# The norms between projection and feed-forward of an eight-core diffusion backbone: pieces of 2, 2 and 4 chunks over three banks, and projections finished half by half

## Chip, cores and metric

One Trainium2 chip, all 8 cores in one launch. The metric is the device time in microseconds of the slowest core. Each core computes the output of 64 of the 512 latent tokens; nothing is exchanged between cores.

## What is computed

Two layers over 512 tokens of 1024 values, one sample, all in fp32. Cut to what matters here:

```python
h = h + 0.5 * m[2] * swiglu(modulate(rms_norm(h), m[0], m[1]), w_ff_in[i, 0], w_ff_out[i, 0])
a = modulate(rms_norm(h), m[3], m[4])          # modulate: a * (1 + scale) + shift
y = fourier_mix(a, ...) if i == 0 else conformer_conv(a, ...)
h = h + m[5] * y
h = h + 0.5 * m[8] * swiglu(modulate(rms_norm(h), m[6], m[7]), w_ff_in[i, 1], w_ff_out[i, 1])
```

swiglu takes (silu(g) * u) @ w_out with g, u of width 2816; conformer_conv is a product to 2048 columns, a gate, a convolution of 31 taps along the tokens, a layer norm, silu and a product. The context tokens that the reference also carries do not reach the output of this depth.

## The kernel before, in words

**Exact products by parts.** A matrix is rounded to a high part (ScalarE, fp32r) and the rest is its low part (VectorE); a product of two fp32 matrices is three products: high by high, high by low part of the weights, low part of the activations by high.

**Two stages.** Up to about 410 us (stage A) a core computes the first feed-forward and the Fourier mixing with the tokens on the free axis. The change does not touch it. In stage B the core holds `h_loc`, a window of 96 tokens (64 own and 16 on either side) on partitions, 1024 values each. The activations, turned so that channels lie on partitions (8 chunks of 128 channels, 96 tokens each, `x_hi` and `x_lo`), are held in TensorE and the weights are streamed past them, 512 columns an instruction.

**Units.** The weights of stage B come in 116 units of 128 x 2048 (1 MB) in the order of use: 4 of fnet_out, feed-forward B (FF_B), feed-forward C (FF_C), 8 of conv_in, 4 of conv_out, feed-forward D (FF_D). A feed-forward has 11 steps of 256 gate and 256 up columns; step i has two "up" units, (i, 0) for chunks 0 to 3 and (i, 1) for chunks 4 to 7, and one "down" unit. The order is up 0, up 1, then up i, down i-2. SyncE issues the transfers in this order, each when its raw slot (9 to 14 of them) is free, which for nearly all is when VectorE has made the low part of an earlier unit (`s_unit`). The high part of a unit (`unit_hi_to`, L810) waits for the landing and for one of five sets of high and low parts, thus for the use of the unit five back (`s_used`). The low part (`unit_lo_to`, L1166) follows. The calls of the two give on each engine, by a written order, how many units are made before which other step. Four units are used whole, as fp32.

**A seam.** There are four norms of h_loc, r = 0 to 3: after fnet_out ahead of FF_B, after FF_B ahead of FF_C, after FF_C ahead of conv_in, after conv_out ahead of FF_D. Each runs so:
- `project` (TensorE) adds a unit into two banks of 512 columns, first all of half 0, then all of half 1. In the last unit the end of half 0 gives `s_proj`.
- `update(r)` (VectorE, L1458, L1461) multiplies a half by the gate row and adds it to h_loc, twice.
- `norm` on ScalarE loads the table of Sqrt, squares each half with a sum (L998), takes the root (L1002) and loads the next table; on VectorE it adds eps (L1493), takes the reciprocal (L1496) and multiplies the halves by it (L1499).
- `turn_normed` (TensorE) fills the wait with the gate row of the next update (`gate_row`, L1866) and with products that nobody reads (`keep_busy`, L1925), and turns the eight chunks into two banks (L1942).
- VectorE scales and shifts four chunks at a time (L1466, L1473), ScalarE rounds them to x_hi (L1012, L1009), VectorE makes the rest x_lo (L1479, L1486).
- `stream_up` starts when x_hi of four chunks is there. ScalarE then copies the gate row (`copy_row`, L974) and goes on with units.

In FF_D the 64 own tokens' high and low parts stand side by side in 128 columns (`x_pair`), so two products do for a chunk, but the first ones need the low part too (`own_up`). In the conv_in stage `conv_gates` on ScalarE copies the rows of a step (L1059), makes units, and applies the sigmoid (L1066); VectorE combines (L1564) and multiplies by taps (L1583).

The unit counts around a seam are these calls of the kernel before:

```python
            unit_hi_to(INDEX[("up", FF_B, 2, 0)])      # ScalarE, ahead of the first norm
                unit_hi_to(ahead_of(last, 4))          # ScalarE, end of window_ff
                unit_lo_to(ahead_of(last, 2))          # VectorE, end of window_ff
            unit_hi_to(INDEX[("up", FF_D, 1, 1)])      # ScalarE, ahead of the last norm
```

Of the kernel before, what the change touches and what calls it, by code (L numbers as in the profile page):

```python
# [29 lines left out]
P = 128  # L30
# [89 lines left out]
def hybrid_backbone(nc, x_pairs, c, head_pairs, ring_pairs, w_mod_first, first_halves, first_units, units, dft_tables, columns, out):  # L120
# [98 lines left out]
    LN_X = 3  # L219
    OWN_SPLITS = 2 * LN_X + 1  # L220
# [9 lines left out]
    with ctx:  # L230
# [79 lines left out]
        square_sums = sb2("square_sums", [P, 2])  # L310
# [95 lines left out]
        def halves(n):  # L406
            return slice(n * HALF_D, (n + 1) * HALF_D)

# [98 lines left out]
        s_h_loc = sem("h_loc_half_updated")  # L507
# [4 lines left out]
        s_n = sem("normed_half_ready")  # L512
        s_n_turned = sem("normed_half_turned")
        s_mod_scaled = sem("scaled_half_ready")
        s_mod_full = sem("modulated_half_ready")
        s_x_hi = sem("x_hi_half_ready")
        s_x = sem("x_half_ready")
# [81 lines left out]
        def _(sp):  # L599
# [90 lines left out]
            for half in range(2):  # L690

                sp.wait_ge(s_h_loc, 2 * 4 + half + 1)
                sp.dma_start(out[:, halves(half)], h_loc[0:OWN, halves(half)]).then_inc(s_out, 16)
# [3 lines left out]
        def _(pool):  # L697
# [34 lines left out]
            pool.wait_ge(s_n, 2 * 3)  # L732
# [3 lines left out]
        def _(act):  # L736
# [251 lines left out]
            unit_hi_to(INDEX[("up", FF_B, 2, 0)])  # L988


            def norm(r, x, next_func, own=False):

                load_table(ACT.Sqrt)
                for half in range(2):
                    act.wait_ge(s_h_loc, 2 * r + half + 1)

                    squares = x_split[:].rearrange("p a k n -> p (a k n)") if own else scratch_n
                    act.activation(squares[0:WIN, halves(half)], h_loc[0:WIN, halves(half)], ACT.Square,  # L998
                                   accum_out=square_sums[0:WIN, half:half + 1]).then_inc(s_sums, 1)
                act.wait_ge(s_total, r + 1)  # L1000
                act.wait_ge(s_sums, 2 * r + 2)
                act.activation(win_std[0:WIN], square_sums[0:WIN, 1:2], ACT.Sqrt, bias=win_sum[0:WIN],  # L1002
                               scale=1.0 / D).then_inc(s_win_std, 1)
                load_table(next_func)
                for half in range(2):
                    full = scratch_t[:, 4 * half * WIN:4 * (half + 1) * WIN].rearrange("p (k n) -> p k n", k=4)
                    act.wait_ge(s_mod_full, 2 * x + half + 1)
                    if own:
                        act.activation(x_pair[:, 4 * half:4 * half + 4, 0:OWN], full[:, :, 0:OWN],  # L1009
                                       ACT.Copy).then_inc(s_x_hi, 1)  # L1010
                    else:
                        act.activation(x_hi[:, 4 * half:4 * half + 4], full, ACT.Copy).then_inc(s_x_hi, 1)  # L1012
# [11 lines left out]
            def window_ff(f):  # L1024
# [9 lines left out]
                unit_hi_to(ahead_of(last, 4))  # L1034
# [42 lines left out]
            norm(0, 0, ACT.Silu)  # L1077
            copy_row(1)
            window_ff(FF_B)
            norm(1, 1, ACT.Silu)  # L1080
            copy_row(2)
            window_ff(FF_C)
            norm(2, 2, ACT.Sigmoid)
# [3 lines left out]
            unit_hi_to(INDEX[("conv_in", 2, 1)])  # L1087
# [16 lines left out]
            for half in range(2):  # L1104
                at = slice(4 * half * OWN, 4 * (half + 1) * OWN)
                act.wait_ge(s_mod_full, 2 * LN_X + half + 1)
# [5 lines left out]
            unit_hi_to(INDEX[("up", FF_D, 1, 1)])  # L1112
            norm(3, LN_X + 1, ACT.Silu, own=True)
# [4 lines left out]
        def _(dve):  # L1118
# [38 lines left out]
            def unit_lo_to(u):  # L1157

                while split[0] <= min(u, len(NAMES) - 1):
# [6 lines left out]
                    dve.tensor_tensor(lo[:], whole_of(v)[:], hi[:].bitcast(F32), ALU.subtract).then_inc(s_unit, 1)  # L1166

# [261 lines left out]
            unit_lo_to(INDEX[("up", FF_B, 1, 0)])  # L1429


            def update_own():

                for half in range(2):
# [5 lines left out]
                    dve.wait_ge(s_scaled, 2 * 4 + half + 1)  # L1440
# [3 lines left out]
            def update(r):  # L1444

                row = CHANGE_ROWS[r]
                n = WIN
                if r == 3:
                    dve.wait_ge(s_bias_row, 1)
                    n = OWN  # L1450
# [870 lines left out]
```

## Time and profile before

| | |
|---|---|
| runs | 795.36, 795.87, 882.35 us, median 795.87 |
| profiled execution | 795.49 us, span 793.6 us on core 2 |
| other cores, span | 788.7 to 792.8 us |
| mean granted clock of TensorE | 0.997 to 1.000 |
| TensorE busy, span | 774.4 us, 98% |
| VectorE busy | 680.0 us, 86% |
| ScalarE busy | 401.0 us, 51% |
| moved by the transfers | 234.94 MB, mean 296 GB/s |

Busy time is the time in which an engine worked on an instruction, the span the time from the first to the last instruction of the core. A granted clock of 1.000 is TensorE at full speed. A row of a timeline gives the start in us from the start of the span, the duration in us, the engine, the line, the operation, what it wrote from what, the shape and how many were merged; in square brackets stand the idle time ahead of it and what ended it. A matmul's duration holds its passage through the array: the next one starts 0.23 us behind it, not 0.39.

### The profile page before, as it was taken

To read this page: it belongs to the slowest core of one execution; us is meant where nothing else is said; L and a number is where in the kernel's file an instruction comes from. 1 tells how busy PE (TensorE), PEld (TensorE's weight loads), DVE (VectorE), ACT (ScalarE), POOL (GpSimd) and SP (SyncE) were. 2 spreads that over 40 slices of the span, in tenths; PEclk is the share of its full clock that TensorE was granted. 3 is DMA by queue.
4 is the path that set the end of the run, shared out by engine and by line. 5 is a ranking of instruction groups with operands and counts; after the bars stand their busy time and mean duration, and the time that the engine had idled before them with its cause. 6 is when DMAs were issued, how large, how long until landed. Compare 5 with 4: busy or idle time off the path is not lost.

```text
span 793.6 us, 9307 instructions; the slowest of 8 cores (788.7 to 793.6 us)
## 1 busy us (share of the span) xinstructions
PE 774.4 (98%) x3690; PEld 598.9 (75%) x3690; DVE 680.0 (86%) x790; ACT 401.0 (51%) x437; POOL 18.5 (2%) x25
## 2 busy tenths in 40 slices
PE   7899999999999999999999999999999999899996
PEld 3588888888888888888897677676767668668784
DVE  3895989879879878988999988879988799989994
ACT  4644212312212321223578777777777754369982
POOL 0000000000000000000420000000000000100000
PEclk9999999999999999999999999999999999999998
DMA  8999999989998997979629899999999983279991
GB/s 266 346 339 346 319 344 343 345 278 308 340 317 299 330 342 248 336 255 331 230 75 317 288 326 347 344 342 323 344 343 346 318 298 125 107 247 346 346 346 53
DMA packets 33036, 234.94 MB, mean 296 GB/s; under 512 B 3681, under 2 KB 3809, under 8 KB 4962
## 3 DMA queue, kind: packets, MB, share of 16 engines
q1 hardware_dynamic: 32848, 234.11, 87.5%
q8 instruction: 29, 0.48, 0.2%
q10 hardware_dynamic: 146, 0.25, 0.2%
q14 instruction: 13, 0.11, 0.1%
HBM read 234.09 MB, written 0.26 MB: 295 GB/s over the span
## 4 chain that ended last, share of the span: by engine, by line
PE 86%; DVE 7%; DMA 5%; ACT 1%; issue 0%; POOL 0%; ACTq 0%; DVEq 0%
PE bank L1641 14%; PE bank L1642 14%; PE bank L1643 14%; PE bank L1993 6%; PE bank L1997 6%; PE bank L1994 6%; PE bank L1647 4%; PE bank L1649 4%; PE bank L1648 3%; DMA raw_unit<-units 3%; PE bank L2030 2%; PE bank L2031 2%; PE bank L1925 2%; DMA ring_blocks<-ring_pairs 2%; DVE ring_blocks L1137 1%; PE bank L1668 1%
## 5 line engine op out<-in xcount | busy, mean ns | idle before, releaser
L1166 DVE TENSOR_TENSOR set_lo<-raw_unit,set_hi 128x2048 fp32r<-128x2048 f32 x87 | 195.2, 2283 | 0.2 <-ACT set_hi L810 0.2
L810 ACT ACTIVATE set_hi<-raw_unit 128x2048 fp32r<-128x2048 f32 x87 | 165.1, 1913 | 28.0 <-PE bank L1649 14.0
L1137 DVE SCALAR_TENSOR_TENSOR ring_blocks<-ring_blocks,silu_b 128x1024 f32<-128x1024 f32 x136 | 161.3, 1218 | 4.2 <-DMA ring_blocks<-ring_pairs 4.2
L1641 PE MATMUL bank<-a_hi,w_hi 128*128 128x512 f32 x336 | 130.7, 389 | 0.0
L1642 PE MATMUL bank<-a_hi,w_lo 128*128 128x512 f32 x336 | 130.7, 389 | 0.0
L1643 PE MATMUL bank<-a_lo,w_hi 128*128 128x512 f32 x336 | 130.7, 389 | 0.0
L783 ACT ACTIVATE tmp_a<-bank 128x512 f32<-128x512 f32 x22 | 13.1, 597 | 144.3 <-PE bank L1643 144.3
L1993 PE MATMUL bank<-set_hi,x_split 128*96 128x512 f32 x208 | 82.5, 396 | 1.9 <-ACT x_split L1012 1.9
L1994 PE MATMUL bank<-set_lo,x_split 128*96 128x512 f32 x208 | 81.8, 393 | 0.0
L1133 DVE TENSOR_TENSOR w_lo<-raw_a,w_hi 128x2048 fp32r<-128x2048 f32 x31 | 70.9, 2286 | 5.1 <-ACT w_hi L762 5.1
L1641 PEld LDWEIGHTS bank<-a_hi,w_hi 128*128 128x128 f32 x336 | 63.1, 188 | 13.2
L1642 PEld LDWEIGHTS bank<-a_hi,w_lo 128*128 128x128 f32 x336 | 63.1, 188 | 13.0
L1643 PEld LDWEIGHTS bank<-a_lo,w_hi 128*128 128x128 f32 x336 | 63.1, 188 | 13.0
L1641 PE MATMUL bank<-p_hi,w_hi 128*128 128x512 f32 (+1 forms) x192 | 71.5, 372 | 0.1
L1642 PE MATMUL bank<-p_hi,w_lo 128*128 128x512 f32 (+1 forms) x192 | 71.3, 371 | 0.0
L1643 PE MATMUL bank<-p_lo,w_hi 128*128 128x512 f32 (+1 forms) x192 | 71.3, 371 | 0.0
L790 ACT ACTIVATE p_hi<-tmp_b 128x512 fp32r<-128x512 f32 x22 | 13.9, 632 | 91.7 <-PE bank L1643 71.2
L762 ACT ACTIVATE w_hi<-raw_a 128x2048 fp32r<-128x2048 f32 x31 | 58.5, 1904 | 0.0
L1997 PE MATMUL bank<-set_hi,x_split 128*96 128x512 f32 x208 | 56.6, 394 | 0.0
L1267 DVE SCALAR_TENSOR_TENSOR h<-bank,half_gate,h 128x512 f32<-128x512 f32 x48 | 35.5, 748 | 20.2 <-PE bank L1643 19.9
L1993 PEld LDWEIGHTS bank<-set_hi,x_split 128*96 128x96 f32 x208 | 33.5, 161 | 16.5 <-issue 2.4
L1997 PEld LDWEIGHTS bank<-set_hi,x_split 128*96 128x96 f32 x208 | 33.5, 161 | 14.3
(230 smaller groups left out, 1233.0 us busy)
## 6 DMA issues: line engine op xcount, KB each, us to landing
raw_unit<-units SPq DMA_DIRECT2D x90, 1024.0 KB, 12.9
ring_blocks<-ring_pairs SPq DMA_DIRECT2D x64, 1024.0 KB, 11.9
raw_a<-first_units SPq DMA_DIRECT2D x31, 1024.0 KB, 11.1
raw_unit_late<-units SPq DMA_DIRECT2D x10, 1024.0 KB, 13.8
gate_rows<-units SPq DMA_DIRECT2D x8, 1024.0 KB, 13.6
conv_memory<-units SPq DMA_DIRECT2D x7, 1024.0 KB, 14.1
ring_blocks<-head_pairs SPq DMA_DIRECT2D x4, 1024.0 KB, 24.5
h<-x_pairs SPq DMA_DIRECT2D x4, 512.0 KB, 8.0
```

The source lines that it names most:

```text
L762: act.activation(w_hi[n % W_BUFS][:].rearrange("p a n -> p (a n)"), raw_a[n % RAW_A][:], ACT.Copy).then_inc(w_hi_ready(n)[0], 1)
L810: act.activation(set_of(v)[0][:], whole_of(v)[:], ACT.Copy).then_inc(s_unit_hi, 1)
L1133: dve.tensor_tensor(lo, raw_a[n % RAW_A][:], hi.bitcast(F32), ALU.subtract).then_inc(w_ready(n)[0], 1)
L1137: dve.scalar_tensor_tensor(out=blk, in0=blk, scalar=1.0, in1=silu_b[:], op0=ALU.mult, op1=ALU.mult, accum_out=mod_dot[:, column:column + 1 ...
L1166: dve.tensor_tensor(lo[:], whole_of(v)[:], hi[:].bitcast(F32), ALU.subtract).then_inc(s_unit, 1)
L1267: dve.scalar_tensor_tensor(out=h[:, d], in0=ps[4 + d % 4][:], scalar=half_gate[:, 0, d:d + 1], in1=h[:, d], op0=ALU.mult, op1=ALU.add).the ...
L1641: pe.matmul(bank, wh, xh, start=start, stop=False, skip_group_check=True)
L1642: pe.matmul(bank, wl, xh, start=False, stop=False, skip_group_check=True)
L1643: return pe.matmul(bank, wh, xl, start=False, stop=stop, skip_group_check=True)
L1993: pe.matmul(bank[0:WIN, :], x_hi[:, kk], wh[:, at], start=kk == 0, stop=False, skip_group_check=True)
L1994: pe.matmul(bank[0:WIN, :], x_hi[:, kk], wl[:, at], start=False, stop=False, skip_group_check=True)
L1997: ins = pe.matmul(bank[0:WIN, :], x_lo[:, kk], wh[:, at], start=False, stop=kk == KD - 1, skip_group_check=True)
```

## The change

1. **Pieces.** The update, the squares and the sums of h_loc go by columns 0 to 511, 512 to 767 and 768 to 1023 (`PIECES`). The multiplication by the reciprocal goes by 0 to 255, 256 to 511 and 512 to 1023 (`N_PIECES`), which are 2, 2 and 4 chunks, turned into banks 4, 6 and 2.
2. **Modulation.** ScalarE makes x_hi straight from the bank, one chunk at a time, with scale and shift as columns (Identity). VectorE makes the full value of each chunk with a two-operand tensor_scalar, and x_lo over four chunks (in FF_D two) at a time. The table for the next function is loaded after the eight chunks.
3. **TensorE.** The whole gate row comes first, then 6 unread products, pieces 0 and 1, 0 or 1 unread products (6 in the last norm), then the first up products chunk by chunk, with piece 2 turned behind the second chunk. Their low parts follow at the end of both units.
4. **Last two units.** The last two units of a projection run half 0 of both, then half 1 of both.
5. **Low parts and order of units.** Between pieces 0 and 1 of an update VectorE makes half of a low part, and the other half after the norm. ScalarE rounds one unit fewer ahead of a norm, two fewer ahead of the first; VectorE one fewer ahead of the first and the last.

```diff
+    PIECES = [slice(0, HALF_D), slice(HALF_D, 3 * HALF_D // 2), slice(3 * HALF_D // 2, D)]
+    N_PIECES = [slice(0, D // 4), slice(D // 4, HALF_D), slice(HALF_D, D)]
+    PIECE_OF = [0, 0, 1, 1, 2, 2, 2, 2]
+    NORM_BANKS = (4, 6, 2)
...
@@ ScalarE
-            unit_hi_to(INDEX[("up", FF_B, 2, 0)])
+            unit_hi_to(INDEX[("up", FF_B, 1, 0)])
...
                 load_table(ACT.Sqrt)
...
+                for n, at in enumerate(PIECES):
+                    act.wait_ge(s_h_loc, 3 * r + n + 1)
...
+                    act.activation(squares[0:WIN], h_loc[0:WIN, at], ACT.Square,
+                                   accum_out=square_sums[0:WIN, n:n + 1]).then_inc(s_sums, 1)
...
+                for k in range(KD):
+                    act.wait_ge(s_n_turned, 3 * r + PIECE_OF[k] + 1)
+                    act.activation(x_pair[:, k, 0:OWN] if own else x_hi[:, k], turned_chunk(k, n), ACT.Identity,
+                                   bias=mod[:, layer, v * KD + k:v * KD + k + 1],
+                                   scale=mod[:, layer, (v + 1) * KD + k:(v + 1) * KD + k + 1]).then_inc(s_x_hi, 1)
                 load_table(next_func)
...
-                unit_hi_to(ahead_of(last, 4))
+                unit_hi_to(ahead_of(last, 3))
...
-            unit_hi_to(INDEX[("conv_in", 2, 1)])
+            unit_hi_to(INDEX[("conv_in", 2, 0)])
...
-            unit_hi_to(INDEX[("up", FF_D, 1, 1)])
+            unit_hi_to(INDEX[("up", FF_D, 1, 0)])
@@ VectorE
-            unit_lo_to(INDEX[("up", FF_B, 1, 0)])
+            unit_lo_to(INDEX[("up", FF_B, 0, 1)])
...
+                for n, at in enumerate(PIECES):
...
+                    if n == 0:
+                        unit_lo_half(0)
...
+                def full(first, last):
+                    n = OWN if own else WIN
+                    dve.wait_ge(s_x_hi, (LN_HI if own else KD * r) + last)
+                    for k in range(first, last):
+                        dve.tensor_scalar(full_chunk(k, n), turned_chunk(k, n),
+                                          mod[:, layer, (v + 1) * KD + k:(v + 1) * KD + k + 1],
+                                          mod[:, layer, v * KD + k:v * KD + k + 1], ALU.mult,
+                                          ALU.add).then_inc(s_x_full, 1)
...
+                for piece in range(3):
+                    normed(piece)
+                full(0, 2)
+                if own:
+                    lo(0, 2)
+                full(2, 4)
+                lo(2 if own else 0, 4)
+                full(4, KD)
+                if own:
+                    lo(4, 6)
+                    lo(6, KD)
                 else:
+                    lo(4, KD)
...
-            unit_lo_to(INDEX[("up", FF_D, 1, 0)])
+            unit_lo_to(INDEX[("up", FF_D, 0, 1)])
             update(3)
-            norm(3, LN_X + 1, 1, 6, own=True)
+            norm(3, 1, 6, own=True)
+            unit_lo_half(1)
@@ TensorE
+            def project_last(before, last, tiles, last_tiles, n, last_ready=None):
...
+                half_of(before, tiles, 0)
+                pe.wait_ge(s_unit, splits(last))
...
+                half_of(last, last_tiles, 0).then_inc(s_proj, 1)
+                half_of(before, tiles, 1).then_inc(s_used, 1)
+                half_of(last, last_tiles, 1).then_inc(s_used, 1)
...
+            def turn_and_first_ups(r, row, name, bank):
+
+                gate_row(row)
+                keep_busy(r, 6)
+                turn_piece(r, 0)
+                turn_piece(r, 1)
+                keep_busy(r, (0, 1, 1)[r])
+                us = [INDEX[name + (half,)] for half in range(2)]
+                for kk in range(KD):
+                    if kk % 4 == 0:
+                        pe.wait_ge(s_unit, splits(us[kk // 4]))
+                    pe.wait_ge(s_x_hi, KD * r + kk + 1)
+                    chunk_products(bank, us[kk // 4], kk)
+                    if kk == 1:
+                        turn_piece(r, 2)
+                for half in range(2):
+                    pe.wait_ge(s_x, 2 * r + half + 1)
+                    rest_products(bank, us[half], half)
...
+                        if i == 0 and k % 2 == 0:
+                            pe.wait_ge(s_x, LN_SPLIT + kk // 2 + 1)
+                        if i == 0 and kk == 2:
+                            turn_piece(3, 2)
...
-                keep_busy(3, 4)
+                gate_row(row)
+                keep_busy(3, 6)
+                turn_piece(3, 0)
+                turn_piece(3, 1)
+                keep_busy(3, 6)
```

## Rows read from the trace of the kernel before

**Rows 1.** The page's chain that ended last, by engine

```profile
PE 86%; DVE 7%; DMA 5%; ACT 1%; issue 0%; POOL 0%; ACTq 0%; DVEq 0%
```

**Rows 2.** Busy time by stretch: PE, PEld, DVE, ACT, POOL, clock, DMA

```profile
444.00:530.00 86.00, 86.00 (x387) 60.23 (x386) 73.57 (x53) 63.68 (x52) 0.00 (x0) 1.00 1.00 335
...
750.00:760.00 10.00, 10.00 (x49) 8.35 (x49) 10.00 (x8) 8.73 (x10) 0.00 (x0) 1.00 0.99 351
```

**Rows 3.** Timeline of the second norm

```profile
528.40 1.92 ACT L810 ACTIVATE set_hi<-raw_unit 128x2048 fp32r<-128x2048 f32 x1 [0.69 <-PE bank L1649]
...
530.47 0.39 PE L1648 MATMUL bank<-set_lo,pt_split 128*96 128x512 f32 x1
...
530.70 0.40 PE L1649 MATMUL bank<-set_hi,pt_split 128*96 128x512 f32 x1
...
531.20 0.69 DVE L1458 TENSOR_TENSOR scratch<-bank,gate_rows 96x512 f32<-96x512 f32 x1
...
532.65 0.63 ACT L998 ACTIVATE scratch<-h_loc 96x512 f32<-96x512 f32 x1 [0.20 <-DVE h_loc L1461]
...
533.46 0.30 ACT L1002 ACTIVATE win_std<-square_sums,win_sum 96x1 f32<-96x1 f32 x1
...
533.99 0.88 DVE L1499 TENSOR_SCALAR scratch<-h_loc,win_rstd 96x512 f32<-96x512 f32 x2
...
534.52 0.95 PE L1942 MATMUL bank<-ident,scratch 96*128 96x96 f32 x8
...
535.11 0.56 DVE L1466 TENSOR_TENSOR scratch<-bank,mod 128x384 f32<-128x384 f32 x1 [0.25 <-PE bank L1942]
...
536.96 0.45 PE L1993 MATMUL bank<-set_hi,x_split 128*96 128x512 f32 x1 [0.62 <-ACT x_split L1012]
...
538.34 1.06 ACT L974 ACTIVATE gate_rows<-bank 96x512 f32<-96x512 f32 x2
```

**Rows 4.** Timeline of the first norm

```profile
430.53 1.92 ACT L810 ACTIVATE set_hi<-raw_unit 128x2048 fp32r<-128x2048 f32 x1 [0.87 <-PE bank L1649]
...
433.86 0.29 ACT L1002 ACTIVATE win_std<-square_sums,win_sum 96x1 f32<-96x1 f32 x1
...
437.36 0.45 PE L1993 MATMUL bank<-set_hi,x_split 128*96 128x512 f32 x1 [0.62 <-ACT x_split L1012]
```

**Rows 5.** Groups of ScalarE and VectorE by shape: count, busy us, mean ns, idle before

```profile
L772 ACT ACTIVATE tmp_c<-normed_in_a,mod 128x512 f32<-128x512 f32 x8 | 6.4, 802 | 0.0
...
L742 ACT ACT_TABLE_LOAD x12 | 15.4, 1283 | 0.2
...
L1520 DVE TENSOR_TENSOR gated_t<-silu_t,bank 96x256 f32<-96x256 f32 x22 | 9.2, 416 | 19.8 <-ACT silu_t L1017 19.8
```

**Rows 6.** Timeline of the convolution's start and middle

```profile
642.51 0.58 ACT L1059 ACTIVATE conv_in_rows<-bank 96x512 f32<-96x512 f32 x1
...
647.36 0.53 DVE L1564 SCALAR_TENSOR_TENSOR conv_memory<-bank,cols,gate_sig 128x96 f32<-128x96 f32 x2
...
671.24 2.16 DVE L1583 TENSOR_TENSOR gate_rows<-conv_memory,cols 128x1920 f32<-128x1920 f32 x1 [1.61 <-PE bank L2123]
```

**Rows 7.** Timeline of the fourth norm

```profile
702.43 0.40 PE L1649 MATMUL bank<-set_hi,x_split 128*64 128x512 f32 x1
...
709.64 0.47 PE L2030 MATMUL bank<-set_hi,x_split 128*128 128x512 f32 x1
...
710.78 2.28 DVE L1166 TENSOR_TENSOR set_lo<-raw_unit,set_hi 128x2048 fp32r<-128x2048 f32 x1
```

**Rows 8.** Tail: timeline, and the clock as in rows 2

```profile
771.82 1.92 ACT L810 ACTIVATE set_hi<-raw_unit 128x2048 fp32r<-128x2048 f32 x1 [1.34 <-DMA raw_unit<-units]
...
774.41 0.29 DVE L1547 TENSOR_TENSOR gated_t<-silu_t,bank 128x128 f32<-128x128 f32 x1 [1.61 <-ACT silu_t L1046]
...
777.25 0.47 PE L2030 MATMUL bank<-set_hi,pt_split 128*128 128x512 f32 x1 [1.44 <-DVE pt_split L1554]
...
778.00:779.00 1.00, 1.00 (x3) 0.78 (x3) 1.00 (x1) 0.00 (x0) 0.00 (x0) 0.50 0.00 0
```

**Rows 9.** The page's DMA issues: count, KB each, median us to landing

```profile
raw_unit<-units SPq DMA_DIRECT2D x90, 1024.0 KB, 12.9
```

More of the change, by code:

```diff
@@ L987, in _, with norm @@
             f_hi(1)
-            unit_hi_to(INDEX[("up", FF_B, 2, 0)])
-            def norm(r, x, next_func, own=False):
+            unit_hi_to(INDEX[("up", FF_B, 1, 0)])
+            def norm(r, layer, v, next_func, own=False):
                 load_table(ACT.Sqrt)
[L994 to L1002, printed above, removed]
-                               scale=1.0 / D).then_inc(s_win_std, 1)
-                load_table(next_func)
[L1005 to L1012, printed above, removed]
@@ L1482, in own_rest @@
[L1482 to L1492 removed]
+                    if n == 0:
+                        unit_lo_half(0)
@@ L1497, in norm @@
                 dve.wait_ge(s_win_rstd, r + 1)
-                for half in range(2):
-                    dve.tensor_scalar(scratch_n[0:WIN, halves(half)], h_loc[0:WIN, halves(half)], win_rstd[0:WIN],
-                                      None, ALU.mult).then_inc(s_n, 1)
-                scale, shift = mod[:, layer, (v + 1) * KD:(v + 2) * KD], mod[:, layer, v * KD:(v + 1) * KD]
-                banks = [ps[b][:, 0:4 * WIN] for b in MISC_BANKS]
-                dve.wait_ge(s_n_turned, 2 * r + 1)
@@ L1870, in gate_row, with project @@
                         ins.then_inc(s_row_mm, 1)
-            def project(u, tiles, start, stop, last):
+            def project(u, tiles, start):
                 wh, wl = set_of(u)
@@ L1947, in stream_up_whole, with turn_piece @@
-            def stream_up_whole(name, half, bank, x):
-                u = INDEX[name + (half,)]
-                pe.wait_ge(s_raw[SLOT[u]], loads(u))
-                pe.wait_ge(s_mod_full, 2 * x + half + 1)
+            def turn_piece(r, piece):
+                pe.wait_ge(s_n, 3 * r + piece + 1)
+                for k in range(KD):
+                    if PIECE_OF[k] == piece:
+                        ins = pe.transpose(turned_chunk(k, WIN), scratch_n[0:WIN, k * P:(k + 1) * P],
+                                           ident[0:WIN, 0:WIN])
+                ins.then_inc(s_n_turned, 1)
@@ L2006, in turn_step, with window_ff @@
                 ins.then_inc(s_turned, 1)
-            def window_ff(f, x, row):
-                for i in range(NI + 2):
+            def window_ff(f, r, row):
+                turn_and_first_ups(r, row, ("up", f, 0), ps[UP_BANKS[0]])
+                for i in range(1, NI + 1):
                     if i < NI:
```

293 lines of the change are left out of this document (149 added, 144 removed).

## The prediction

> **What bounds the kernel now.** I read the chain that ended last by engine, then busy time by stage, then the timeline around each of the four norms of h_loc, then the tail. The chain is 86% TensorE [rows 1]: look for places where TensorE waits, since elsewhere only fewer products help. In the two 96-row feed-forwards TensorE is never idle, while VectorE works 74 us of 86 and ScalarE 64 [rows 2]. In the last feed-forward VectorE is as full as TensorE, 10.00 of 10.00 us [rows 2]: a delay of VectorE there has almost no gap to vanish in. So I ask of each seam what TensorE gains, and what ScalarE and VectorE owe afterwards.
>
> The second norm shows a seam [rows 3]. Products issue every 0.23 us and the last ends its issue at 530.93. VectorE begins the second half of the update 0.27 us later, at 531.20, two passes of 0.69 us; ScalarE squares, and the root starts at 533.46. The passes that apply it start at 533.99, eight transposes at 534.52, VectorE scales at 535.11, and the first product of the next matrix comes at 536.96, 6.03 us after the last one. Gate rows and unread products fill part of it.
>
> **Update by halves.** The first half of the projection is complete 12 products before the last instead of 6 (1.4 us more), so the first half of the update ends ahead of the last product, and half a low part (1.14 us, half of the 2.28 of [rows 7]) fits behind it. After the last product, however, two passes of 0.69 become four of 256 elements. One such pass is 0.42 [rows 5], together 1.68 against 1.38: 0.3 us worse. The last square is over 256 elements; ScalarE takes 1.92 us for 2048 elements and 0.63 for 512, so 0.84 ns an element and 0.2 us fixed, which gives back 0.2. The root starts at about 533.5: nothing gained. The added vector operation on the sum is a 0.15 us one beside a square.
>
> **From root to product.** The first pass is 256 wide instead of 512 (0.44), two transposes (0.12 each by the eight in 0.95) come instead of four, and ScalarE reads the bank itself. The nearest row to its chunk operation (scale and shift from columns) is 0.80 for 512 elements [rows 5], which by that slope is 0.45 for 96. Bounds: 0.28, fixed part plus 96 elements with no cost for the columns, and 0.45; I take 0.42 for the first and 0.33 from start to start, since successive ones overlap. Transposes start at 534.4, ScalarE at 534.8, the first product at 535.2: 1.75 us earlier. Behind two chunks stand four transposes (0.46 us), hidden before. A chunk feeds two products, 0.46 us, more than ScalarE's 0.33, so the eight high chunks flow; the low parts (four full chunks of about 0.27 and a pass of 0.56) end by 539.9 and are wanted at 540.3. The 24 products end at 541.2 instead of 542.5: **1.3 us gained**, where only TensorE counts.
>
> **What ScalarE owes.** This term decides. Before, it had rounded the fourth unit ahead at 528.40, before the norm [rows 3]; the change stops at the third. Its eight chunks end at 538.1. Only then come the table load, 1.28 [rows 5] with a 0.2 function behind it, and the row copy of 1.06 [rows 3], which began at 538.34 before: 540.5. Then the fourth unit: rounded by 542.4, its low part (2.28) by 544.7. TensorE wants it 12 products after 541.2, at 544.0, and **waits 0.75 us**. The next units are on time by 1 to 3 us, because ScalarE and VectorE have room in this stage. Net gain of the second norm 0.55.
>
> The first norm spends the same 3.50 us from root to product [rows 3, 4]. But there ScalarE rounded a unit from 430.53 to 432.45 and the root waited for it until 433.86, 3.6 us after a last product at 430.27 (that rounding, too, starts some 0.26 after it). The change moves the unit behind the norm, and the root comes 2.55 after it. Gain 1.05 + 0.55 = **1.6**.
>
> The table load could be dearer in its new place. In rows it is 1.28 us and the next function follows. The Trainium skill, ScalarE: Activation LUTs, section "What ACT_TABLE_LOAD costs", gives about 2.66 us for a switch, with a drain behind the load. By it each of four seams would owe 1.2 more, some 4.7 in the sum; by the row nothing, and I go by the row.
>
> **Third norm, into the convolution.** Again the fourth unit is late. ScalarE's row copy ends near 640.1, two units 643.9, the copy of the first conv_in rows (642.51 before, 0.58 long, [rows 6]) 644.4, two units that stand ahead of the sigmoids 648.0, the sigmoids 648.6. VectorE, which started on them at 647.36 [rows 6], starts at 648.7: **1.35 late**. TensorE waits 1.0 and 1.7 us for the row copies. VectorE runs without a gap from there to 669.6 and waits only at 671.24, 1.61 us for TensorE, which has itself waited on VectorE's products. About 1.1 of the 1.35 reaches the end of the convolution, instead of a gain.
>
> **Fourth norm, into the last feed-forward.** The last product issues until 702.66 and the first own product comes at 709.64 [rows 7]. The root gains 0.5 (VectorE no longer has a whole low part ahead of the update). The first products could start at 708.05. They stop after four chunks: the last piece is transposed behind the second chunk, and ScalarE's four chunks (to 710.95), VectorE's four (1.0) and a low part (0.28) stand behind it one after another, so TensorE waits 2.0 us from 710.3 to 712.3 and ends the first step at 714.15 instead of 713.3. Worse, ScalarE's table load and row copy end at 713.4, the unit that was rounded ahead before is rounded by 715.2, and VectorE starts its low part at 715.25 instead of 710.78: 4.5 us of lag in a stage whose VectorE is full. Until the last up unit it has about 1.0 us of gaps, and 1.61 before 774.41, where it waited behind a unit that landed at 771.82 [rows 8]. What is left is 4.5 - 1.0 - 1.6 = **1.9 us later**. The transfers themselves are hidden: SyncE issues the one that waits for the split low part at 713.7, some 11 us later, and behind it all others. But at 351 GB/s [rows 2] a unit moves in 3.0 us and lands a median 12.9 us after its issue [rows 9]: the queue is that deep. Were that cover gone, each gap in the stream would move the end one for one.
>
> **Sum.** -1.6 - 0.55 + 1.1 + 1.9 = +0.85 us. Against this execution (795.49; span 793.6) it makes 796.3; the median of the runs shown is 0.38 above it, so **796.7**. Bounds: with no debt at all (ScalarE's chunk at 0.28 and every unit in time) the seams give 2.4, 1.3, 1.3 and 0.5, or 790.4; with the chunk at 0.45 and no overlap of successive ones, each seam owes 0.6 to 1.0 more, 799.7.
>
> **Rivals.**
> *The debt is covered.* The end of the last stage hangs on a transfer: ScalarE waited 1.34 us for a landing at 771.82 [rows 8]. If the landings set the end whatever VectorE's lag, only the earlier start of that stream counts: -1.05, or 794.8. If the 0.75 waits and the convolution's delay are absent as well, as they are when ScalarE's chunks are quick, it is 792. For it: VectorE's gaps in 770 to 780. Against: VectorE is full from 710 to 770.
> *The clock falls in the new waits (slower).* TensorE's waits are new in kind: 1.0 and 1.7 us in the convolution, 2.0 and 1.4 around 712 to 717. In the tail a wait of 1.44 us up to 777.25 was followed by a granted clock of 0.50, 1.2 GHz [rows 8], and eight products took 0.43 instead of 0.23 each: 1.6 us. It decides if two of the four waits are followed so: +3.2, or 799.9. Against: most short waits here left the clock at 1.00. The Trainium skill, TensorE: Matmul & The Clock Gate, section "What's actually happening", says that the clock is set by how busy TensorE has been; rows show both outcomes after a wait.
> *The longer table switch* of the page would give 4.7 more, 801.4; rows speak against it.
> *The order by halves does nothing by itself* (the update after the last product is no shorter) is part of my forecast.
>
> **How the numbers follow.** Forecast 0.50; debt covered 0.32; clock 0.15; longer switch 0.03. 2% of 796 is 16 us, about what a measurement tells from no change; no case comes near it, so within 2% has 0.98. The range is 791.8 to 800.2: it takes in both rivals' times and nearly all of the bounds. The forecast's own range is 794.5 to 798.5.
>
> **What would show it.** In the second norm: root unchanged within 0.1, first product about 4.3 us after the last one, ScalarE's next rounding 9.6 after it, and one TensorE wait on a low part of about 0.75. In the convolution VectorE's first combination 1.3 later against the last product of the stage before. In the fourth norm a wait of TensorE on a low part near 2 us and the first whole low part about 12.6 us after the last product. Wrong if ScalarE's chunks are well under 0.3, if the rounding of the late unit is in time, or if the last low parts still wait for transfers; then the time is near 792. A clock under 1.00 between 705 and 720 would show the slower rival.

## The result and the profile after

The changed kernel takes 798.31 us (median of 6 runs, 797.61 to 798.65), the kernel before on the same chip 795.21: a ratio of 1.0036, 95% interval 1.0026 to 1.0047. That is 0.36% slower, some 2.9 us by the ratio and 3.1 between the medians, where 0.85 were forecast; no change by the bound of 2%, but clear of the noise. The profiled execution is the quickest of the six, 797.61 us. One execution of the kernel before took 882.35 us with lowered clocks, and two later runs, before_late and first_ahead, fell on a chip in such a state, so only their undisturbed stretches are read. Spans and clocks of all cores after the change:

```profile
core 0: 795.1 us, clock 1.000
core 1: 793.8 us, clock 1.000
core 2: 793.4 us, clock 0.998
core 3: 795.5 us, clock 1.000
core 4: 795.8 us, clock 0.998
core 5: 795.4 us, clock 0.995
core 6: 795.1 us, clock 1.000
core 7: 793.7 us, clock 0.998
```

The slowest core went from 793.6 to 795.8, and the quickest from 788.7 to 793.4. I cut each core's time at E, the moment at which the last product of a projection has been issued (its start and 0.23 us), and at the first product of conv_out. Medians over the eight cores in us:

| stretch | before | changed | forecast |
|---|---|---|---|
| feed-forward B with the first norm | 100.65 | 99.37 (-1.28) | -1.6 |
| feed-forward C with the second norm | 99.61 | 99.36 (-0.25) | -0.55 |
| third norm and conv_in stage | 59.54 | 60.92 (+1.38) | +1.1 |
| conv_out | 12.59 | 12.59 | 0 |
| fourth norm and last feed-forward | 88.54 (87.4 to 90.9) | 91.92; 93.5 on cores 4 and 5 (+3.4) | +1.9 |

The direction of each term is right, the sizes are not: the first three came out 0.3 us worse than forecast, the last 1.5. The time lies inside the stated range, but the change is over three times the forecast one. The last stretch is the term that misses most. The second norm in the timeline of the changed kernel (slowest core; E is 529.37; columns: start, duration, engine, line, operation, idle ahead of it):

```profile
529.64 0.42 DVE L1490 TENSOR_TENSOR scratch<-bank,gate_rows 96x256 f32<-96x256 f32 x1 [0.24 <-PE bank L1697]
...
531.95 0.29 ACT L1023 ACTIVATE win_std<-square_sums,win_sum 96x1 f32<-96x1 f32 x1
...
532.87 0.65 PE L1998 MATMUL bank<-ident,scratch 96*128 96x96 f32 x4 [0.20 <-DVE scratch L1525]
...
533.29 1.40 ACT L1029 ACTIVATE x_split<-bank,mod 128x96 fp32r<-128x96 f32 x4 [1.05 <-PE bank L1998]
...
533.87 0.45 PE L2006 MATMUL bank<-set_hi,x_split 128*96 128x512 f32 x1
...
536.80 1.28 ACT L759 ACT_TABLE_LOAD   x1
...
538.20 1.06 ACT L991 ACTIVATE gate_rows<-bank 96x512 f32<-96x512 f32 x2
539.15 5.51 ACT L827 ACTIVATE set_hi<-raw_unit 128x2048 fp32r<-128x2048 f32 x3
...
541.09 4.49 DVE L1186 TENSOR_TENSOR set_lo<-raw_unit,set_hi 128x2048 fp32r<-128x2048 f32 x2 [1.32 <-ACT set_hi L827]
...
543.44 0.48 PE L2006 MATMUL bank<-set_hi,x_split 128*96 128x512 f32 x1 [0.52 <-DVE set_lo L1186]
```

Read it against [rows 3]. The root stands 2.58 us after E (2.53 before). From root to first product it takes 1.92 us instead of 3.50: 1.6 gained. Then the bill: ScalarE's chunks end at 536.8, the table load and the row copy follow, and only at 539.15, 9.8 after E, does the rounding of the fourth unit begin. VectorE waits 1.32 us for it and TensorE 0.52 us for VectorE. The first norm now looks the same, with its root 2.58 after E instead of 3.59 [rows 4].

The fourth norm (E is 702.23), against [rows 7]:

```profile
706.15 1.29 ACT L1029 ACTIVATE x_split<-bank,mod 128x64 fp32r<-128x64 f32 x4 [1.06 <-PE bank L1998]
709.49 1.29 ACT L1029 ACTIVATE x_split<-bank,mod 128x64 fp32r<-128x64 f32 x4 [2.06 <-PE bank L1998]
710.80 1.28 ACT L759 ACT_TABLE_LOAD   x1
...
710.82 1.10 DVE L1532 TENSOR_SCALAR scratch<-bank,mod 128x64 f32<-128x64 f32 x4 [2.18 <-ACT x_split L1029]
...
712.26 0.47 PE L2092 MATMUL bank<-set_hi,x_split 128*128 128x512 f32 x1 [1.85 <-DVE x_split L1542]
...
713.16 3.71 ACT L827 ACTIVATE set_hi<-raw_unit 128x2048 fp32r<-128x2048 f32 x2
...
715.10 2.29 DVE L1186 TENSOR_TENSOR set_lo<-raw_unit,set_hi 128x2048 fp32r<-128x2048 f32 x1 [1.65 <-ACT set_hi L827]
```

ScalarE stands idle 2.06 us for the last piece, because it is turned behind products that wait themselves for a low part; VectorE stands idle 2.18 and 1.65. Its first whole low part starts 12.87 after E; before, 8.12. What the lag displaced is seen in ScalarE's waits from 700 to 795 us. Before the change, on its slowest core:

```profile
ACT set_hi L810 <- DMA raw_unit<-units: 1.9, 2, 1.3
ACT set_hi L810 <- DMA gate_rows<-units: 0.7, 1, 0.7
```

(waiting line, releaser, us in total, times, longest). The changed kernel has no such row on any core: no landing holds anybody there any more. Before, ScalarE's waits for landings came to 0.2 and 0.3 us on the two quickest cores (87.4 for the stretch), 0.7 to 0.9 on the next (87.7 to 87.9), 2.0 on two (89.2 and 89.3) and 2.7 on two (89.6, and 90.9 with a fall of the clock besides). Without such waits six of the changed kernel's cores lie within 0.05 us of each other.

### The profile page after: what moved, and what is told of

It is laid out like the page before. It is cut to its first block, busy times and chain, and to the rows that moved or that the text cites. A ratio compares the mean times of both kernels' runs of the same rounds, so it can differ in the third digit from the quotient of the medians.

```text
span 795.8 us, 9283 instructions; the slowest of 8 cores (793.4 to 795.8 us)
## 1 busy us (share of the span) xinstructions
PE 769.6 (97%) x3670; PEld 594.7 (75%) x3670; DVE 683.8 (86%) x828; ACT 407.5 (51%) x469; POOL 18.5 (2%) x25
## 4 chain that ended last, share of the span: by engine, by line
PE 83%; DVE 10%; ACT 4%; DMA 1%; issue 1%; POOL 0%; ACTq 0%; DVEq 0%
PE bank L1689 15%; PE bank L1691 15%; PE bank L1690 15%; PE bank L2006 5%; PE bank L2007 5%; PE bank L2013 5%; DVE set_lo L1186 4%; PE bank L1695 4%; PE bank L1697 4%; PE bank L1696 3%; PE bank L2092 3%; PE bank L2093 3%; DMA cols<-column_table 1%; PE bank L2116 1%; ACT set_hi L827 1%
## 5 line engine op out<-in xcount | busy, mean ns | idle before, releaser
L1186 DVE TENSOR_TENSOR set_lo<-raw_unit,set_hi 128x2048 fp32r<-128x2048 f32 x83 | 186.3, 2283 | 5.6 <-ACT set_hi L827 5.6
L827 ACT ACTIVATE set_hi<-raw_unit 128x2048 fp32r<-128x2048 f32 x87 | 164.3, 1911 | 17.4 <-PE bank L2013 10.3
```

What stands on the lines that cost most here:

```text
L827: act.activation(set_of(v)[0][:], whole_of(v)[:], ACT.Copy).then_inc(s_unit_hi, 1)
```

## Which cores set the time

Six cores need 91.9 us for the last stretch, cores 4 and 5 need 93.5. Busy time by stretch on core 4, then on core 0, placed alike against E (columns: busy time of PE, PEld, DVE, ACT and POOL with counts, granted clock, share and rate of the transfers):

```profile
726.00:728.00 2.00, 1.25 (x6) 1.06 (x7) 2.00 (x3) 2.00 (x2) 0.00 (x0) 1.00 0.99 266
728.00:730.00 2.00, 2.00 (x7) 1.53 (x6) 1.98 (x3) 1.65 (x5) 0.00 (x0) 0.54 0.94 324
730.00:732.00 2.00, 2.00 (x7) 1.60 (x6) 2.00 (x3) 2.00 (x2) 0.00 (x0) 0.61 1.02 324
```

Core 0:

```profile
727.00:729.00 2.00, 1.31 (x6) 1.13 (x7) 2.00 (x3) 2.00 (x3) 0.00 (x0) 1.00 1.07 320
729.00:731.00 2.00, 2.00 (x11) 1.65 (x10) 1.97 (x3) 1.65 (x5) 0.00 (x0) 1.00 0.94 320
```

On both, TensorE waited 1.8 us for VectorE's low part of an own step (L1599) just ahead of this. On core 4 the granted clock then fell to the lower level, 1.2 GHz (the rows mix both levels), and eight products were issued every 0.43 us instead of 0.23: 1.5 us. Some 17 us after the last of them it reaches the other engines, in ScalarE's and VectorE's rows of core 4:

```profile
748.49 0.60 ACT L1062 ACTIVATE conv_in_rows<-bank 128x512 f32<-128x512 f32 x1 [1.42 <-PE bank L2089]
...
749.64 0.29 DVE L1592 TENSOR_TENSOR gated_t<-silu_t,bank 128x128 f32<-128x128 f32 x1 [1.92 <-ACT silu_t L1066]
```

On core 0 VectorE's wait at this step was 0.27. Cores 2, 5 and 7 had such a fall earlier too, 10 us after E behind the 1.85 us wait, and cores 2 and 7 still end with the others: the 1.3 us that TensorE waits for VectorE at the next low part on the other cores are gone on these. So a fall cost nothing at 10 us and all of its 1.5 at 25 us.

## Experiments

Theory: the debt of ScalarE (the fourth unit late behind chunks, table load and row copy) and the place of the last turning in the fourth norm make VectorE late, and in the last feed-forward each us of that lag is paid. Rivals: the norm in pieces costs by itself; the order by halves carries a gain or a loss; the transfers set the end. Below, "lag" is the start of the first whole low part after the last E, "last" the stretch from there to the end; "ratio" is to the kernel before on the same chip.

**Row copy in ScalarE's idle time**

```diff
                                scale=1.0 / D).then_inc(s_win_std, 1)
+                copy_row(r + 1)
                 n = OWN if own else WIN
...
-            copy_row(1)
...
-            copy_row(4)
```

> The changed kernel, except that ScalarE copies the gate row (1.06 us) between the root and the first chunk of each norm, where it was idle for about 1.1 us, instead of behind the eight chunks. The late fourth unit is then rounded 1.06 us earlier at every seam. Theory (ScalarE's debt behind the norm costs the time): root and first product stay where they were (2.58 and 4.50 us after the last product, within 0.2); the wait for the fourth unit's low part in the second norm (0.52) goes, the conv_in stage gives about 1.0 back, the last feed-forward about 1.1; 2.5 us less than the changed kernel, about 795.8. Rival (the last feed-forward is slow because of its piecewise norm and TensorE's 2.0 us wait there, not because of the late unit): at most 1.0 less, 797.3 or more, and the stretch from the last norm to the end stays at 91.9 us.

795.27 us against 795.74 of before, ratio 0.9989 (0.998 to 0.9999); the changed kernel stood 3.1 above its before, so the edit is worth some 3.6 by the medians, and 3.2 by the stretches, where 2.5 were expected: B and C take 98.59 each (0.78 less, not 0.5 in one of them), conv_in 59.96 (0.96 less), last 91.26 (0.66 less). Timeline of ScalarE in its second norm (E is 528.71); the copy is free there:

```profile
531.29 0.29 ACT L1023 ACTIVATE win_std<-square_sums,win_sum 96x1 f32<-96x1 f32 x1
531.49 1.06 ACT L991 ACTIVATE gate_rows<-bank 96x512 f32<-96x512 f32 x2
532.64 1.40 ACT L1030 ACTIVATE x_split<-bank,mod 128x96 fp32r<-128x96 f32 x4
```

The chunks start 3.93 after E, as they did (3.92). In the last feed-forward the lag fell by 0.68 rather than 1.06, as the root came 0.27 later (why is open), and "last" by 0.66.

**Table load behind the late unit**

```diff
-                load_table(next_func)
...
                     unit_hi_to(INDEX[("up", f, i, 1)] + SETS - 1)
+                    if i == 0:
+                        load_table(ACT.Silu)
```

(The last feed-forward and the conv_in stage get the same lines at their own place.)

> The changed kernel, except that the table for the next function (1.28 us and 0.20 us of a first small operation) is loaded only ahead of the first silu or sigmoid, behind the late unit's rounding, instead of behind the eight chunks. Theory (debt): the late unit is rounded 1.5 us earlier; the second norm's wait for it goes; in the last feed-forward VectorE starts its first whole low part about 3.3 us after the place it had in the kernel before, instead of 4.75, and the stretch to the end shortens by 1.0 to 1.5; in the conv_in stage nothing is won, since the load lies ahead of the sigmoid all the same. About 796.3. Rival (piecewise norm of the last feed-forward): 797.6 or more.

795.42, ratio 0.9995 (0.9984 to 1.0005). B and C 98.60, conv_in 60.66, lag 11.33 and last 91.45. The lag fell by 1.5 as expected, the stretch by only 0.5: the load now stands ahead of the first copy of own rows, and the rounding behind that copy comes late for VectorE. Timeline of the slowest core (E is 701.91), first ScalarE, then VectorE:

```profile
716.84 1.28 ACT L759 ACT_TABLE_LOAD   x1
...
718.72 1.90 ACT L827 ACTIVATE set_hi<-gate_rows 128x2048 fp32r<-128x2048 f32 x1
...
720.65 2.29 DVE L1191 TENSOR_TENSOR set_lo<-gate_rows,set_hi 128x2048 fp32r<-128x2048 f32 x1 [0.72 <-ACT set_hi L827]
```

The load itself took 1.28 us and its first function 0.20 in either place.

**Both**

> Both edits together: gate row copied between root and first chunk, table loaded behind the late unit. The late unit's rounding comes 2.5 us earlier than in the changed kernel. Theory (debt): second norm 0.5 better, conv_in stage 1.0 better, last feed-forward 2.5 better with VectorE's lag at its first whole low part down from 4.75 to 2.2 us: 794.2. If lag beyond the gaps counts one for one, the last stretch (before: 88.5, changed: 91.9) is 89.4. Rival (piecewise norm): the stretch stays above 91 and the time above 796.8.

793.26, ratio 0.9969 (0.9956 to 0.9981). B and C 98.6, conv_in 59.69, lag 11.41, last 90.76. The window stages gained no more than by either edit: one suffices there. The last stretch missed its 89.4 by 1.4, and the lag its 10.3 by 1.1: VectorE no longer waits for the late unit at all, but still 2.18 us for the last piece. VectorE on the slowest core (E is 700.74):

```profile
709.60 1.10 DVE L1534 TENSOR_SCALAR scratch<-bank,mod 128x64 f32<-128x64 f32 x4 [2.18 <-ACT x_split L1030]
...
712.15 6.69 DVE L1188 TENSOR_TENSOR set_lo<-raw_unit,set_hi 128x2048 fp32r<-128x2048 f32 x3
```

**Old order of the last two units, fourth unit ahead again**

```diff
                 half_of(before, tiles, 0)
+                half_of(before, tiles, 1).then_inc(s_used, 1)
                 pe.wait_ge(s_unit, splits(last))
...
                 half_of(last, last_tiles, 0).then_inc(s_proj, 1)
-                half_of(before, tiles, 1).then_inc(s_used, 1)
...
-                unit_hi_to(ahead_of(last, 3))
+                unit_hi_to(ahead_of(last, 4))
```

(ScalarE's three other counts go up by one unit too, and VectorE's half low part moves ahead of the update.)

> The changed kernel with the last two units of each projection in the old order, so that the set of the last but one is free early enough for ScalarE to round the fourth unit ahead of the norm as before; half of the third unit's low part stands ahead of the whole update instead of between its pieces. Pieces, direct chunks and unread products stay. Theory: the update after the last product is two passes of 0.42 twice as well, so the root stays near 2.6 us and the first product near 4.5 us after the last one; the debt is gone, so the 1.3 us of every seam stay: first 1.6, second 1.3, conv_in stage 0.5 to 1.0 better than the kernel before, last feed-forward no worse than 0.5: 791.5, and 790 to 793. Rival (the order by halves carries the gain): the root comes 1 us later and nothing is gained, 795.5 to 797.

793.22, ratio 0.9968 (0.9957 to 0.998), 1.7 above what was expected. The root is at 2.58 in every window norm. Timeline of its second norm, first VectorE, then ScalarE, which has rounded the fourth unit ahead:

```profile
529.41 0.69 DVE L1494 TENSOR_TENSOR h_loc<-h_loc,scratch 96x512 f32<-96x512 f32 x1
530.08 0.42 DVE L1491 TENSOR_TENSOR scratch<-bank,gate_rows 96x256 f32<-96x256 f32 x1
...
527.28 1.92 ACT L827 ACTIVATE set_hi<-raw_unit 128x2048 fp32r<-128x2048 f32 x1 [0.69 <-PE bank L1696]
```

So the order by halves does nothing for the root. It also lets the fourth unit's set come free only 6 products ahead of the end instead of 12: a rounding of 1.92 us would then begin 1.1 us ahead of E at the earliest, in the way of the squares. No run has the order by halves with the fourth unit ahead, so this last step is argued. B and C 98.59; conv_in 59.50, which is no better than before (59.54), though the debt is gone: VectorE's first combination starts at 16.9 after E (16.8 before), right behind VectorE's own low parts in both. The last stretch, 90.2 on four cores and 91.8 on the four where the clock fell 23 us after E, still stands above before, so the debt isn't all of it: the idle 2.2 us of VectorE for the last piece are still there (lag 11.13). The four cores without that fall had one 10 to 12 us after E, free of charge, and with it no wait near 23 us.

**Last piece of the fourth norm turned early**

```diff
                 turn_piece(3, 1)
-                keep_busy(3, 6)
+                turn_piece(3, 2)
+                keep_busy(3, 3)
...
-                        if i == 0 and kk == 2:
-                            turn_piece(3, 2)
```

> The changed kernel with one edit in the fourth norm: the last piece (four chunks) is turned right behind the first two, where six unread products stood (three are left), instead of behind the first own products. In the changed kernel ScalarE waits 2.06 us and VectorE 2.2 us for that turning, and TensorE then 2.0 us for a low part. Theory (in the last feed-forward VectorE alone sets the end, so each us that it stands still after the norm is paid in full): VectorE's first whole low part comes 2.0 us earlier (10.9 instead of 12.86 us after the last product), the stretch from there to the end shortens from 91.9 to 89.9, TensorE's 2.0 us wait goes: 796.2. Rival (the transfers or TensorE's own waits set the end): the stretch shortens by less than 0.7, 797.5 or more.

795.74, ratio 1.0004 (0.9995 to 1.0014); the change itself had 1.0036. Lag 10.71, last 89.8 on five cores and 91.4 on three, those with a fall of the clock 23 us after E. Timeline of VectorE in its fourth norm (E is 702.67); it now goes through without a wait for the chunks:

```profile
708.79 0.29 DVE L1542 TENSOR_TENSOR x_split<-scratch,x_split 128x128 fp32r<-128x128 f32 x1
709.11 1.10 DVE L1532 TENSOR_SCALAR scratch<-bank,mod 128x64 f32<-128x64 f32 x4
...
713.39 4.49 DVE L1186 TENSOR_TENSOR set_lo<-raw_unit,set_hi 128x2048 fp32r<-128x2048 f32 x2 [1.65 <-ACT set_hi L827]
```

2.16 less lag gave 2.1 less time: one for one. The low part still waits 1.65 for the late unit, and everything ahead of the norm is unchanged.

**Old order, fourth unit ahead, piece turned early**

> The kernel of pieces_only (norms in pieces, last two units in the old order, fourth unit rounded ahead) with the early turning of the last piece in the fourth norm. In pieces_only the first whole low part of the last feed-forward started 11.1 us after the last product and the stretch took 90.2 us, 91.8 on the five cores on which the granted clock fell some 23 us in. Theory (VectorE one for one): 9.1 and 88.3; with no wait of TensorE near 23 us no clock falls there either; 791.2. Rival (floor from transfers): the stretch does not go under 89.5, 792.8 or more.

791.79, ratio 0.9957 (0.994 to 0.9973): 3.4 us faster than before, a version that beats both kernels. Lag 8.98, which leaves 0.86 of the 4.75 to the norm in pieces itself. The last stretch is 88.0 on the quickest core and 90.0 on the slowest; two cores did have a fall of the clock, 21 to 22 us after E behind a wait of 1.65 us, against what I expected. The 88.0 stands on a core without any wait for a landing, the 90.0 on one that waited 2.25 us for three. ScalarE's waits on the slowest core show the landings again:

```profile
ACT set_hi L827 <- DMA raw_unit<-units: 1.0, 1, 1.0
...
ACT set_hi L827 <- DMA raw_unit_late<-units: 0.7, 1, 0.7
```

So below 89 the rival of the landings begins to hold: from here the transfers and VectorE share the end.

**With the row copy moved as well**

> As pieces_turn, and the gate row copied between root and first chunk. The window stages are at 98.6 us already and have nothing more to give. Theory: ScalarE is free 1.06 us earlier behind each norm, which shows in the conv_in stage (0.5) and in the last feed-forward (0.5 to 1.0, less 0.28 for a later first chunk there): 790.3. Rival (ScalarE is no longer late once the fourth unit is ahead): same as pieces_turn within 0.4.

791.99, ratio 0.9956 (0.994 to 0.9971): the rival. With the fourth unit ahead nothing waits for ScalarE (lag 8.98, unchanged).

**With the table load too**

> As pieces_row_turn, and the table for the next function loaded only ahead of the first silu or sigmoid. Theory: with the fourth unit ahead, the load hides behind nothing that waits for ScalarE in the window stages; in the last feed-forward it moves from ahead of the units to ahead of the first copy of own rows, and gives between 0.5 less and 0.3 more there: 790.0. Rival (each us of ScalarE still counts): 789.0.

792.36, ratio 0.9958 (0.9942 to 0.9974): no gain again, neither the 790.0 of the theory nor the 789.0 of the rival.

**Order by halves, debt paid by all three edits**

> The changed kernel, its last two units half by half and its unit counts kept, with the three edits that pay the debt: row copied between root and first chunk, table loaded late, last piece of the fourth norm turned early. It tells what the order by halves is worth once ScalarE is in time. Theory (the order itself does nothing for the root, and costs only through the set that comes free late): feed-forwards B and C 98.6 each, conv_in stretch 59.7, last feed-forward 88.8: 792.4, some 0.6 more than pieces_turn. Rival (the order by halves gains once the debt is gone): a root before 2.4 us and a time under 791.3.

792.06, ratio 0.9953 (0.9935 to 0.9971). B and C 98.59, conv_in 59.69, last 88.77, root 2.58 in the window norms. This version beats both kernels too, by as much as pieces_turn within the intervals. Its twin in the old order is all_four. Against that the order by halves is neutral in B and C and gains nothing anywhere: conv_in is 0.18 longer, the lag 9.26 instead of 8.98, and the quickest core's last stretch 88.6 instead of 88.0. In the times the 0.8 us do not show.

**Before with ScalarE's counts of the change**

```diff
-                unit_hi_to(ahead_of(last, 4))
+                unit_hi_to(ahead_of(last, 3))
```

(One of four such lines.)

> The kernel before with ScalarE's four unit counts of the change and nothing else: one unit fewer rounded ahead of a norm (two fewer ahead of the first). Norms, products and low parts as before. Theory (the debt by itself): first norm 1.05 better (root at 2.55 instead of 3.6 us after the last product), second norm unchanged, conv_in stage up to 1.0 longer, last feed-forward with its first whole low part 2.4 us later (10.5 instead of 8.1 us after the last product) and about 2.0 longer: 1.5 us slower than before, 797.2. Rival (the late unit costs only together with the norm in pieces): 1.0 us faster than before, 794.7.

The time, 837.85 us beside 835.01 of before, says nothing here. On core 0, undisturbed from the first E on, B is 100.44, C 99.61, conv_in 59.54, lag 10.54 and last 89.6. The same kernel ran again elsewhere.

> The same kernel as before_late (the kernel before with ScalarE's four unit counts of the change), whose first look fell on a chip with lowered clocks; its undisturbed stretches showed feed-forward B 0.2 us shorter than before, feed-forward C and the stretch into conv_out unchanged, and the last feed-forward 1.8 us longer on the quick cores. Theory (the debt by itself costs in the last feed-forward alone): 1.0 to 1.6 us slower than before, about 797.0. Rival (slowest cores wait for landings there anyway and take it up): within 0.4 of before.

795.39, ratio 1.0003 (0.9993 to 1.0013): the rival. B 100.43, C 99.59, conv_in 59.56, lag 10.54, last 90.16 in the median and 89.6 to 91.2. Two things are learnt. The cores without a wait for landings or a fall of the clock take 89.6 instead of 87.4, 2.2 us for 2.4 of lag, and the median core pays 1.6; but the slowest core, 793.2, is no slower than before's, which had waited 2.7 us for landings where this one waited 0.8. And the first root came at 3.36, not at 2.55: VectorE worked on low parts until the update. The change needed both counts lowered there.

**One unit more ahead of the first norm**

```diff
-            unit_hi_to(INDEX[("up", FF_B, 1, 1)])
+            unit_hi_to(INDEX[("up", FF_B, 2, 0)])
```

> The kernel of pieces_turn with one edit: ScalarE rounds one unit more ahead of the first norm, the one whose set is freed by the last product of fnet_out, as in the kernel before. Theory: this rounding starts at the last product and takes 1.9 us, the squares stand behind it, the root comes at 3.6 instead of 2.58 us after the last product, and feed-forward B takes 99.6 instead of 98.59: 1.0 us slower than pieces_turn. Rival (something else held the root, or the stage takes it up): feed-forward B stays at 98.6.

On the six cores with the clock at 1.00 through feed-forward B, the root was at 3.77 and the stretch took 99.78, 1.2 more than 98.59. ScalarE in the first norm of core 3 (E is 451.52):

```profile
451.79 1.91 ACT L827 ACTIVATE set_hi<-raw_unit 128x2048 fp32r<-128x2048 f32 x1 [0.86 <-PE bank L1696]
453.61 0.19 ACT L759 ACTIVATE table_dummy<-eps_col 128x1 f32<-128x1 f32 x1
453.70 0.62 ACT L1019 ACTIVATE scratch<-h_loc 96x512 f32<-96x512 f32 x1
...
455.29 0.29 ACT L1023 ACTIVATE win_std<-square_sums,win_sum 96x1 f32<-96x1 f32 x1
```

The rounding waits for the last product and the squares stand behind it. (The time, 822.86 us on the chip of before_late, is not compared.)

## Why the prediction came out as it did

- **First norm, -1.6: measured -1.28.** Root 2.58 after E as forecast (2.55). A later root counts in full there (first_ahead: 1.19 later, stretch 1.19 longer), so the earlier one is worth 1.0 (1.05 forecast). The debt was charged here too, inside the 0.55, and came: a step of 0.92 instead of 0.23 us at the fourth unit, 14 us after E. Without it the stretch is 2.06 below before (pieces_only), where 1.05 and 1.3 had been counted. What missed is the 1.3, as in the second norm.
- **Second norm, -0.55: measured -0.25.** The root did not move, the rounding came at 9.8 after E (9.6), TensorE lost 0.69 at the fourth unit (0.75). The gain of the seam was taken too large, and that term is mis-sized: pieces_only has it without debt, 1.02 instead of 1.3. ScalarE's first chunk came where it was expected, 3.92 after E, but the first product stood 0.58 behind it instead of 0.4, at 4.50 after E, and the 24 products ended at 10.56, not at 10.3.
- **Third norm and conv_in, +1.1: measured +1.38.** VectorE's first combination starts 18.3 after E against 16.8 before [rows 6], 1.5 late (1.35). TensorE's waits for the row copies were shorter than forecast, 0.5 and 1.2 instead of 1.0 and 1.7. The row copy alone moved back takes 0.96 off the stretch. Without any debt it is as long as before (pieces_only), so the 1.3 that the bounds gave this seam were never there.
- **Fourth norm and last feed-forward, +1.9: mis-sized.** The lag was right (4.75, 4.5 forecast), SyncE's issue (11.25 after E, 11 forecast) and the 1.85 us wait of TensorE (2.0) too. Of the lag the runs give 2.15 to the late turning of the last piece, 1.73 to the late fourth unit and 0.86 to the rest of the norm. What failed is the subtraction of 1.0 and 1.6 for gaps, read from the slowest core and taken as the kernel's. That core waited 2.7 us for landings and had a fall of the clock in its tail [rows 8]; against a changed core without a fall it would have paid only 1.0, from 90.9 to 91.9. The cores that had hardly waited paid the lag nearly whole, 87.4 to 91.9, and the median core 3.4. The cost of a lag thus depends on the core: a waiting core pays little, a full one everything, and the change made all eight full. Then one fall of the clock on any of them sets the time.
- **The clock.** The rival asked for two falls that count, 3.2 together, in the waits of the convolution and between 712 and 717. One fall that counts came on cores 4 and 5, behind a later wait that the forecast did not have (1.76 us, 24.5 after E), and those cores set the time of the profiled execution: +1.6. My sum had no term for a fall at all. The sign that the rival named, a clock under 1.00 between 705 and 720, did show on cores 2, 5 and 7, and cost nothing there. In each of the other five executions the slowest core is one with a mean clock of 0.995, at 795.8 to 796.9 us. The falls aren't special to the change either: before_late_again has three of eight cores with one, 22 to 24 us after E.
- **The sum.** On the slowest cores: -0.26 by 430.01 instead of 430.27 at the first E, -1.30, -0.25, +1.38 and +2.63 (90.90 to 93.53) make +2.2, against +0.85. The first three terms are 0.9 above the forecast together, the last 0.7, the start 0.3 below. That the last is off by only 0.7 is luck in part: on this core 0.9 less was paid than the sum said, and the fall that it left out put 1.6 on top. The profiled execution is the quickest of the six; what the others have more, 0.7 us in the median, no trace shows. And the 796.7 stood on a base of 795.87; on the 795.21 measured beside the change it would have been 796.1, so the miss is 2.2 us rather than the 1.6 between the times.
- **Longer table switch.** The chunks end at 536.78, the load runs from 536.80 for 1.28 us, and its first function of 0.20 us follows at 538.09. By the Trainium skill, ScalarE: Activation LUTs, section "What ACT_TABLE_LOAD costs", a switch is some 2.66 us; no run here shows that, and the measurement decides: 1.28 us and no drain in sight.
- **Debt covered** failed as a rival for this change (the landings had vanished from the waits), but it is what the slowest cores of before_late_again did.
- **The order by halves does nothing by itself** held: the root did not move, and it gained nothing once the debt was paid.

## What to carry to other kernels

Work moved behind a norm to clear the way for it must fit before its next reader: count what already stands there on that engine (here 2.5 us of table load and row copy), and look for idle time inside the norm; 1.06 us fitted between root and first chunk for nothing in three of the four norms, and for 0.27 us in the fourth. When two edits come together, ask which makes the other necessary: the order by halves gained nothing and took away the early unit. Read the tail on each core, not on the slowest alone: a gap that belongs to one core's late transfer is no reserve of the kernel.

## What the runs showed that I had not expected

A fall of the granted clock after one and the same TensorE wait came on some of eight equal cores and not on others. In the changed kernel it came on 3 of 8 behind the wait of 1.85 us at 10 us after E, and on 2 behind that of 1.72 to 1.80 us at 24.5; in pieces_only on all four cores that had a wait of 1.64 us near 23 us. What decides on which core is not shown. Each lasted 6 to 9 products, 0.43 apart, and cost TensorE 1.2 to 1.65 us. What reached the end depended on whether TensorE would have waited for VectorE there anyhow: nothing at 10 us, all of it at 25 us, and 0.6 us where it fell into the conv_in stage (cores 0 and 6 of table_late). Since the time is that of the slowest core, one core in eight is enough.
